# The last two experts of a mixture layer: both first matrices, then both second ones, and an output scatter in 64-row products

### What is the reference?

```python
hmid = x2[tok] @ w_mlp1[e] + b_mlp1[e]                 # 1024 x 2048
glu = jnp.minimum(hmid[:, :D_FF], SWIGLU_LIMIT)
lin = jnp.clip(hmid[:, D_FF:], -SWIGLU_LIMIT, SWIGLU_LIMIT)
act = glu * jax.nn.sigmoid(SWIGLU_ALPHA * glu) * (lin + 1.0)
y = act @ w_mlp2[e] + b_mlp2[e]                        # 1024 x 1024
return y.astype(F32) * gb[:, None]
...
out = jnp.zeros((T, D), F32).at[slot_tok].add(ys.reshape(n_slots, D))
```

### Which lines change?

For the last pair alone, SP loads A's first matrix, B's first, A's second, B's second. B's second matrix goes into the slots of the ring that held the first half of B's first matrix, with semaphores of their own (`last_landed`). TensorE does both first layers before both second layers. B's activation gets a buffer of its own (`act_last`). The rows of each expert stay in half-array layout: one copy of 128 partitions by 512 takes bank 4 to `y_rows[u]`, and the scatter multiplies the upper and the lower 64 partitions by themselves, with a matrix `put` (for A) or `put_last` (for B) that holds the expert's slots twice, on partitions 0 to 63 and on 64 to 127 (VectorE makes it in `gated_twice`, TensorE turns it, ACT copies it out). This makes 12 products with 64 rows each (`scatter_rows`) in place of 6 with 128 rows; A's six stand between the two halves of B's second layer. The outputs are copied and stored by token group c instead of by column half.

```diff
-        with sp.Fori(3, N_EXP) as e:
+        with sp.Fori(3, N_EXP - 2) as e:
             load_expert(e, e)
...
+        e_last = [item_of(n_loop * 2 + u) for u in range(2)]
+        sp.wait_ge(*at("mm1", n_loop * 16))
+        for p in (0, 2, 4, 6):
+            load(e_last[0], p, ring_place(expert_slot(p), p), landed[expert_slot(p)])
+        load_expert(e_last[1], n_loop * 2 + 1, (0, 2, 4, 6))
+        sp.wait_ge(*at("mm2", n_loop * 8))
+        for p in (8, 9, 10, 11):
+            load(e_last[0], p, ring_place(p, p), landed[p])
+        for j in range(4):
+            sp.wait_ge(*at("mm1", n_loop * 16 + 8 + (j + 1)))
+            load(e_last[1], 8 + j, ring[:, expert_slot(j), :], last_landed[j])
...
-        first_of_pair(pair)
+        first_layer(pair, 0)
+        pe.wait_ge(*at("put", pair))
+        pe.wait_ge(*at("y_evac", pair * 4))
+        scatter(pair, range(0, 4))
+        turn_hidden(pair, 0)
+        scatter(pair, range(4, 8))
...
+            if 3 <= k < 6:
+                turn_x(k - 3, 0)
+            if k == 6:
                 pe.wait_ge(*at("gpicks", pair + 1))
+                pe.wait_ge(*at("act", pair * 4 + 2))
                 for c, (a, n) in enumerate(TOK):
-                    ins = tr(TB[1][:, a:a + n], gpick[0:n, c, :])
+                    tr(TB[1][:, a:a + n], gpick[0:n, c, :])
+                    ins = tr(TB[0][:, a:a + n], pick[0:n, c, :])
...
-        pe.wait_ge(*at("y_evac", pair * 4 + 2))
-        second_layer(pair, 1, range(0, 2))
+        second_layer(pair, 0, range(4))
+
+        def scatter_rows(u, c):
+            a, n = TOK[c]
+            own = (put, put_last)[u]
+            for r in range(2):
+                ins = mm(OB[r][c][0:n, :], own[64 * r:64 * r + 64, a:a + n], y_rows[u][64 * r:64 * r + 64, :],
+                         start=False, stop=(u == 1))
+                if u == 1:
+                    ins.then_inc(sem("y_ps"), 1)
+
+        pe.wait_ge(*at("y_first", 1))
+        second_layer(pair, 1, range(0, 2), last=True)
         turn_x(2, 1)
-        second_layer(pair, 1, range(2, 4))
-        for half in range(2):
-            pe.wait_ge(*at("y_evac" if half == 0 else "y_last", pair * 4 + 3 if half == 0 else 1))
-            for c, (a, n) in enumerate(TOK):
-                mm(OB[half][c][0:n, :], put[:, a:a + n], y_e[:, 512 * half:512 * half + 512], start=False).then_inc(sem("y_ps"), 1)
+        for c in range(3):
+            scatter_rows(0, c)
+        second_layer(pair, 1, range(2, 4), last=True)
+        pe.wait_ge(*at("y_last", 1))
+        for c in range(3):
+            scatter_rows(1, c)
...
+        act.wait_ge(*at("mm2", pair * 8 + 4))
+        fn(y_rows[0], B[4][:, :], ACT.Copy).then_inc(sem("y_first"), 1)
+        act.wait_ge(*at("mm2", pair * 8 + 8))
+        fn(y_rows[1], B[4][:, :], ACT.Copy).then_inc(sem("y_last"), 1)
...
+        gated_twice(0, own_e[0], first_of(pair * 2), gpick)
+        gated_twice(1, own_e[1], first_of(pair * 2 + 1), pick).then_inc(sem("gpicks"), 1)
...
-        dve.wait_ge(*at("mm2", pair * 8 + 8))
-        v.tensor_copy(y_e[64:128, 512:1024], B[4][64:128, :]).then_inc(sem("y_last"), 1)
```

More of the change, by code:

```diff
@@ L330, in build_program @@
     N_SPARE = 4
+    last_landed = [sem(f"last_landed{j}") for j in range(4)]
     spare_landed = [sem(f"spare_landed{i}") for i in range(len(SPARE_FREE))]
@@ L477, in build_program @@
     places = moe(BLK * (N_BLK + 1))
-    put = moe(T)
+    put, put_last = moe(T), moe(T)
     y_e = cols(hT_flat, 1024, 1024)
     y_out = h2_nat
+    act_last = cols(scr, 0, 512)
+    y_rows = [cols(y_e, 512 * u, 512) for u in range(2)]
     def bc(v, n):
@@ L1248, in turn_hidden, with second_layer @@
                 ins.then_inc(sem("hT_ps"), 1)
-        def second_layer(pair, u, js):
+        def second_layer(pair, u, js, last=False):
             for j in js:
@@ L1253, in second_layer @@
                     pe.wait_ge(*at("act", pair * 4 + (2 * u + j // 2 + 1)))
-                s = 8 + j
-                pe.wait_ge(landed[s], (pair * 2 + (u + 1)) * 16 + landed_pre[s])
+                if last:
+                    s = expert_slot(j)
+                    pe.wait_ge(last_landed[j], 16)
+                else:
+                    s = 8 + j
+                    pe.wait_ge(landed[s], (pair * 2 + (u + 1)) * 16 + landed_pre[s])
                 for k in range(2):
@@ L1721, in _ @@
         pair = n_loop
-        first_of_pair(pair)
-        put_evac(pair, B[3])
+        fn(stat[:, 101:102], eps_col, ACT.Sigmoid)
+        glu_evac(pair, 0)
+        gate_half(pair, 0, 0)
+        gate_half(pair, 0, 1)
+        act.wait_ge(*at("put_ps", pair + 1))
+        fn(put, B[3][:, 0:T], ACT.Copy)
+        fn(put_last, B[2][:, 0:T], ACT.Copy).then_inc(sem("put"), 1)
         glu_evac(pair, 1)
@@ L1726, in _ @@
         gate_half(pair, 1, 1)
[L1727 to L1733, removed]
+        act.wait_ge(*at("mm2", pair * 8 + 4))
+        fn(y_rows[0], B[4][:, :], ACT.Copy).then_inc(sem("y_first"), 1)
+        act.wait_ge(*at("mm2", pair * 8 + 8))
+        fn(y_rows[1], B[4][:, :], ACT.Copy).then_inc(sem("y_last"), 1)
+        for c, (_, n) in enumerate(TOK):
+            act.wait_ge(*at("y_ps", 2 * c + 1))
+            fn(y_out[0:n, c, 0:512], OB[0][c][0:n, :], ACT.Copy).then_inc(sem("y_act"), 1)
     @block.vector
@@ L2195, in accumulate, with activate @@
                 v.tensor_tensor(xT[:, d, :], xT[:, d, :], B[5 + d % 3][:, 0:T], ALU.add).then_inc(sem("acc_done"), 1)
-        def activate(pair, u, half, b1):
+        def activate(pair, u, half, b1, out=act_e):
             n = 2 * u + half
@@ L2210, in activate @@
             dve.wait_ge(*at("sg", pair * 4 + (n + 1)))
-            v.tensor_tensor(act_e[:, 256 * half:256 * half + 256], t[:, 256:512], sg[half], ALU.mult).then_inc(sem("act"), 1)
+            v.tensor_tensor(out[:, 256 * half:256 * half + 256], t[:, 256:512], sg[half], ALU.mult).then_inc(sem("act"), 1)
         def b1_of(e):
@@ L2237, in gated_picks, with gated_twice @@
             ins.then_inc(sem("gpicks"), 1)
+        def gated_twice(u, e, first, dst):
+            for c, (a, n) in enumerate(TOK):
+                for r in range(2):
+                    ins = v.tensor_scalar(dst[0:n, c, BLK * r:BLK * r + BLK], block_of(first)[0:n, :],
+                                          expert_col(pos_n, n, c, e), expert_col(gate_n, n, c, e), ALU.is_equal, ALU.mult)
+            return ins
         def next_picks(u, e, first):
@@ L2270, in _ @@
         first_expert(pair, own_e[0])
[L2271 removed]
+        gated_twice(0, own_e[0], first_of(pair * 2), gpick)
+        gated_twice(1, own_e[1], first_of(pair * 2 + 1), pick).then_inc(sem("gpicks"), 1)
         lin_evac(pair, 1)
[L2273 to L2282 removed]
+        activate(pair, 1, 0, b1_of(own_e[1]), act_last)
+        activate(pair, 1, 1, b1_of(own_e[1]), act_last)
+        for c, (_, n) in enumerate(TOK):
+            dve.wait_ge(*at("y_ps", 2 * c + 2))
+            v.tensor_copy(y_out[0:n, c, 512:1024], OB[1][c][0:n, :]).then_inc(sem("y_dve"), 1)
 _INS = ['x_prompt', 'x_sample', 'cache_swa_k', 'cache_swa_v', 'state_gdn', 'state_conv', 'cache_mem_k', 'cache_mem_v',
```

25 lines of the change are left out of this document (11 added, 14 removed).

### Where does the old version spend its time?

How to read it: one execution, slowest core, us unless ns; L and a number is a source line. 1 busy time by engine, 2 the same in 40 slices (tenths; PEclk the granted TensorE clock), 3 DMA queues, 4 the chain that set the end, 5 groups by cost and what they waited for, 6 DMA issues and landing times.

```text
span 1402.4 us, 17627 instructions
## 1 busy us (share of the span) xinstructions
PE 1346.7 (96%) x6392; PEld 700.7 (50%) x6392; DVE 435.8 (31%) x1164; ACT 275.9 (20%) x562; POOL 23.4 (2%) x53
## 2 busy tenths in 40 slices
PE   8999999999999999999999999999999999999998
PEld 6887777897677333433333333333333433334333
DVE  4036252545832213322132121322213322132222
ACT  4232724212313210111111101111110111101111
POOL 3000000000000000000000000000000000000000
PEclk9999999999999999999999999999999999999999
DMA  8744322213598689999999999999999999999995
GB/s 262 251 161 150 95 65 87 65 61 114 185 344 366 278 330 419 426 427 425 426 428 426 427 426 425 427 426 427 426 424 427 428 426 426 425 425 428 427 425 216
DMA packets 84696, 464.47 MB, mean 331 GB/s; under 512 B 5523, under 2 KB 41469, under 8 KB 51712
## 3 DMA queue, kind: packets, MB, share of 16 engines
q1 hardware_dynamic: 82960, 458.28, 80.6%
q0 software_dynamic: 1520, 5.40, 1.3%
q10 hardware_dynamic: 176, 0.22, 0.1%
HBM read 459.09 MB, written 5.83 MB: 332 GB/s over the span
## 4 chain that ended last, share of the span: by engine, by line
PE 75%; DMA 18%; ACT 3%; DVE 3%; issue 1%; SPq 0%; DVEq 0%; ACTq 0%
PE bank L682 70%; DMA ring<-in_w_mlp 18%; PE bank L686 5%; ACT arena L1641 0%; DMA arena<-in_x_prompt 0%; ACT arena L1400 0%; ACT arena L1537 0%; DVE arena L2202 0%; ACT ring L1422 0%; ACT arena L1536 0%; ACT L1400 0%; DVE arena L2208 0%; DVE arena L2211 0%; DVE arena L1944 0%; ACT arena L1402 0%
## 5 line engine op out<-in xcount | busy, mean ns | idle before, releaser
L682 PE MATMUL bank<-ring,arena 128*64 128x512 f32 (+3 forms) x3264 | 709.2, 581 | 32.7 <-DMA ring<-in_w_mlp 22.8
L682 PEld LDWEIGHTS bank<-ring,arena 128*64 128x64 f32 (+2 forms) x3264 | 236.2, 138 | 458.8 <-issue 383.2
L682 PE MATMUL bank<-arena 128*128 128x264 f32 (+17 forms) x1272 | 303.6, 394 | 8.9 <-ACT arena L1400 1.7
L682 PE MATMUL bank<-arena,ring 128*128 128x264 f32 (+1 forms) x1136 | 263.6, 387 | 2.5 <-ACT ring L1422 1.2
L682 PEld LDWEIGHTS bank<-arena 128*128 128x128 f32 (+7 forms) x1272 | 173.0, 179 | 132.2 <-issue 90.8
L682 PEld LDWEIGHTS bank<-arena,ring 128*128 128x128 f32 x1136 | 210.2, 190 | 45.7 <-issue 11.0
L2190 DVE COPY arena<-bank 128x512 f32<-128x512 f32 x32 | 22.1, 692 | 532.1 <-PE bank L682 532.1
L686 PEld LDWEIGHTS bank<-arena 128*128 128x128 f32 (+5 forms) x712 | 86.5, 168 | 60.4 <-issue 54.3
L686 PE MATMUL bank<-arena 128*128 128x128 f32 (+5 forms) x712 | 108.4, 287 | 8.1 <-DMA arena<-in_x_prompt 6.0
L1678 ACT ACTIVATE arena<-bank 128x512 f32<-128x512 f32 x32 | 19.1, 597 | 393.5 <-PE bank L682 393.5
L1674 ACT ACTIVATE arena<-bank 64x512 f32<-64x512 f32 x63 | 37.2, 591 | 148.6 <-PE bank L682 147.8
(11 more groups left out here) (326 smaller groups left out, 424.8 us busy)
## 6 DMA issues: line engine op xcount, KB each, us to landing
ring<-in_w_mlp SPq DMA_DIRECT2D x126, 2048.0 KB, 23.2
ring<-in_w_mlp SPq DMA_DIRECT2D x128, 1024.0 KB, 19.6
ring<-in_w_in SPq DMA_DIRECT2D x25, 1024.0 KB, 5.2
ring<-in_w_branch SPq DMA_DIRECT2D x6, 1024.0 KB, 9.7
ring<-in_w_mem_kv SPq DMA_DIRECT2D x4, 1024.0 KB, 16.1
ring<-in_cache_mem_k SPq DMA_DIRECT2D x4, 1024.0 KB, 5.3
ring<-in_cache_mem_v SPq DMA_DIRECT2D x4, 1024.0 KB, 7.0
ring<-in_w_out SPq DMA_DIRECT2D x4, 1024.0 KB, 9.6
```

Of the source, the lines that this page charges most:

```text
L682: return nc.tensor.matmul(out, lhsT, rhs, start=start, stop=stop, skip_group_check=True)
```

### How fast was the old version?

| | us |
|---|---|
| median of 3 runs (1404.38 to 1406.32) | 1404.99 |
| time of the profiled execution | 1404.77 |
| its span, first to last instruction | 1402.4 |
| TensorE busy in the span | 1346.7 |

### What was expected?

The end was taken as bound by TensorE's own work with short waits, not transfers; 0.35 + 0.33 - 0.14 + 0.75 + 0 + 0.1 + 0.25 = 1.64, rounded 1.6, on 1404.77 gave 1406.4 us, range 1404.5 to 1408.6.

### Faster or slower?

Run time stayed within half a per cent, up by 0.15%.

| | before | after |
|---|---|---|
| median, us (20 runs each) | 1405.21 (1404.32 to 1406.54) | 1407.30 (1404.24 to 1409.12) |
| ratio after/before, 95% interval | | 1.0015 (1.0009 to 1.0022) |
| time of the profiled execution | 1404.77 | 1405.61 |
| its span | 1402.4 | 1403.3 |

A forecast was written before the change was run, and what follows sets the result against it.

The forecast's parts named there:

- Rival 2: Behind the last landing: if TensorE waited for weights at the end, the new order would pay, giving 1397.3 us; chance 0.05.
- Rival 3: Load queue runs dry where A's transfers wait for a whole layer: +2.7 us, 1409.1 us; chance 0.03.
- The cover: Preceding expert's 4 MB second matrix still coming in, 6.3 us, hiding the 2.7 us A's loads need to get going.
- Five of the six: Six terms: scatter's last product +0.35, transposes +0.33, A's activation -0.14, second-layer wait +0.75, scatter 0, last copies and stores +0.35.
- the scatter's 0: 24 passes of 64 rows, taken as full side-by-side pairs, cost nothing extra; no overlap at all would cost +5.2 us.
- The largest: Between the two second layers TensorE waits for ACT's copy of A's rows from shared bank 4: +0.75 us.
- the transposes: Turning of `put` ahead of B's second layer has six transposes instead of three: +0.33 us.
- A's activation: At A's second layer the activation is already there, so a wait goes: -0.14 us.
- the end: Last copies and stores of the output: +0.1 us for the copies and +0.25 for the stores.
- its 0.25 for the stores: Two 512 KB stores now closer together: second may come 0.5 us late or not at all; half of it taken.
- The 32-row row: Profile row, 14 passes of 32 rows by 512 columns in 1.99 us, taken as nearest to the 64-row scatter products.
- the two heads: Early 64-row products, eight passes in 0.93 us together or 1.38; as a guide they gave the scatter +1.7 us.

The follow-up runs named there:

- the order alone: Changed kernel's order of loads and layers, with rows, scatter, copies and stores as in the kernel before; 1407.15 us, ratio 1.0012 to the kernel before.
- the waits are covered: Changed kernel with B's second layer in its own bank and other work moved into TensorE's waits; 1404.71 us, ratio 0.9997 to the kernel before; again 1404.87 us.

### Why was the prediction right?

**What bounds the end.** TensorE and not the transfers: shown from both sides, by two MB fewer (no change) and by six `turn_x` fewer (-6.3 us). Rival 2 needed TensorE to wait for weights at the end; it does not.

**The loads.** A's four transfers, which wait for a whole layer, cost nothing: B's first layer starts at 1354.70, which is 1355.60 on the clock of before, the predicted 1355.6, and the weight loads' wait for A's last first-matrix piece ends at 1345.26, which is 1346.16 on that clock, where it ended before. Behind it no wait in the changed kernel's profile has a transfer as its releaser. Rival 3 is out. The cover itself was not taken away in any run.

**The terms.** Five of the six lie within 0.07 us of the prediction, with the scatter's 0 right between bounds of 0 and 5.2. The largest was undersized, 0.96 for 0.75. I had taken it from the last evacuation, where TensorE goes on 0.04 us after ACT's copy; here the chain has 0.23 us of "issue" between the copy's end (1384.45) and the next product (1384.68). The trace has two instructions of TensorE there ahead of the first weight load at 1384.65: one that waits for `y_first` (L1271, 1384.47) and the wait for `last_landed0` (L1274, 1384.57). In the order alone the wait for ACT's copy stands on the weight load itself, the wait for `last_landed0` came 5.6 us earlier (L1275, 1381.39), and only 0.04 us pass. So the 0.2 us go with the place of the wait among TensorE's instructions and not with the copy; no run moves that wait alone. The misses of the transposes (-0.05), of A's activation (-0.07) and of the end (-0.03) took off 0.15, so that the sum came out at 1.7 for 1.64: that it is this near is partly luck. So is the end's size: its 0.25 for the stores was the middle between half a microsecond and nothing, and some 0.2 came (behind the last copy 3.77 - 0.68 = 3.09 us against 3.45 - 0.59 = 2.86).

**The 64-row products.** The 32-row row was the right neighbour, not the two heads. The Trainium skill, TensorE: Matmul & The Clock Gate, section Part 3: Packing small matmuls, says that products on different row groups run at the same time; the runs agree, 2.95 us side by side and 5.79 with neighbours on the same rows. The Trainium skill, TensorEngine Tiling (Array Packing), section Key Properties, has a switch of the tiling mode drain TensorE; no price for it beyond that of any other change of form is seen here, 2.88 us for A's block with its way out into another shape, against 5.82 for both blocks in one piece where the waits are covered.

**The time.** 1407.3 was measured, 1406.4 predicted. Of the 0.9 us, 0.1 is the sum and 0.4 the base (a median of 1405.2 in this comparison, 1404.77 in the profiled execution). The remaining 0.4 has the size of what the prediction had no term for: the changed kernel's executions end 2.2 to 2.4 us behind their spans, those of the kernel before 1.8 but for one in 89. My base was another such exception, with 2.4, so the two profiled executions do not show the difference. That the 20 executions of before in this comparison had 1.8 is an estimate, as their spans are not on record; the ratio's interval alone allows +1.3 to +3.1 us.

### What carries over to other kernels?

Before bringing a transfer forward, look for the last place where the critical engine waits for one: behind it the earlier end of the transfers was worth nothing here, and the reordering paid only in the waits that it made or covered. An accumulator bank that two consecutive layers share costs an exposed evacuation when they become neighbours (1.1 us here); a second bank removes it, and other work beside the copy does so too, as for the last evacuation where the waits are covered. To resolve a microsecond in a program whose runs spread by five, compare traces from a common instruction to the end, and not spans; then look at device time less span as well, because a part of a change can lie behind the last instruction.

### What did the hardware show that I had not expected?

**Behind the last instruction.** The 0.5 us between executions whose time is 2.2 to 2.4 us and those whose time is 1.8 us above the span go with one transfer of 8 KB of instructions that lands behind the span (table above). The kernels with the new scatter show the longer time in every execution, the kernel before in its first profile and in one of 89, the order alone in none of ten. Why is open.

**The clock.** The spread of the runs comes largely from ahead of the change, and it is not the changed kernel's: the stretch starts anywhere from 1314.98 to 1319.87 us (table above), while its length repeats. In the profile of before run again, an early stage has a gap in the granted clock (columns as above):

```profile
195.00:201.00 6.00, 4.82 (x33) 3.40 (x31) 3.78 (x10) 0.00 (x0) 2.14 (x4) 1.00 0.07 23
201.00:208.00 7.00, 6.82 (x20) 4.92 (x19) 5.63 (x9) 0.00 (x0) 0.00 (x0) 0.51 0.00 0
208.00:214.00 6.00, 6.00 (x28) 5.12 (x27) 0.11 (x2) 1.26 (x5) 0.00 (x0) 1.00 0.00 0
```

The clock is 0.51, which is the lower level (1.2 GHz), for 7 us while TensorE is busy for 6.82 of them; the same program in its first profile has 1.00 there. Of 89 executions of the kernel before, on three chips, 22 with a mean clock of 1.000 have a median of 1404.0 us, the 67 others 1405.5. The changed kernel's 31 have 1405.8 (5) and 1407.8 (26), so with the clock alike it stands 1.8 and 2.3 above. The version with the waits covered has 1402.1 (4) and 1404.9 (19), 1.9 and 0.6 below. By its last stretch and the 0.5 us behind the span one would expect 1.2 below; the four executions at the full clock are too few to say that the clock makes the difference.
